# Layer 3's up products from seven half products of 256 tokens in place of eight

## The edit

Layer 3 joins the layers whose pairs, but for the first three, are seven half products. Its halves are of 256 tokens, so the width becomes a function of the layer (`half_width`) where it was the constant 384. Nineteen pairs are changed: 4 in the first chunk, 7 and 8 in the others. Ahead of the first of them the sums and differences of the token halves are made (`turned`, `turned_high`, `turned_low`), for which the normed input is kept whole in float32 (`kept`, `whole`), and the down products of each chunk begin with a pair (`down_pair`). The tiles of the down products' input get other places.

```diff
--- before.py
+++ after.py
@@ -22,7 +22,7 @@
 FT = FF // P
 CHUNKS = ((5, 4, 4, 4, 5), (7, 7, 8), (5, 4, 4, 4, 5), (7, 7, 8))
 LAST = [len(c) - 1 for c in CHUNKS]
-HALVED = (0, 2)
+HALVED = (0, 2, 3)
 TAIL_AT = 4
 WIDE_DOWN = (0, 4, 4, 3)
 EARLY = [(3, v) for v in range(16)]
@@ -304,12 +304,12 @@
         self.top = split
         self.XF = t("XF", [P, 3, 4, Q])
         self.top = stage + 12 * 1024
-        self.D1 = t("D1", [P, 2, 8, S], F32R)
-        self.top = stage + 12 * 1024
-        self.D3 = t("D3", [P, 8, 2, T], F32R)
-        tiles = [self.D2 if l in HALVED else self.D3 if segments(l) == ALL else self.D1 for l in range(4)]
-        self.DH = [d[:, 0, :, :] if d is self.D1 else d[:, :, 0, :] for d in tiles]
-        self.DL = [d[:, 1, :, :] if d is self.D1 else d[:, :, 1, :] for d in tiles]
+        self.D1 = t("D1", [P, 8, 2, S], F32R)
+        self.top = split + 18 * 1024
+        self.D4 = t("D4", [P, 8, 2, S], F32R)
+        tiles = self.D2, self.D1, self.D2, self.D4
+        self.DH = [d[:, :, 0, :] for d in tiles]
+        self.DL = [d[:, :, 1, :] for d in tiles]
         self.top = stage + 60 * 1024
         self.TF = t("TF", [P, KT, T])
         self.top = wide
@@ -477,9 +477,14 @@
     return M.SQ4[k - 4] if tag == "1b" else M.WK[k % 2]
 
 
-def half_banks(ps, s):
-
-    return [bank(ps, b)[:, 0:Q] for b in ((0, 1, 2), (5, 4, 3))[s]]
+def half_width(l):
+
+    return segments(l)[-1][1] // 2
+
+
+def half_banks(ps, s, q):
+
+    return [bank(ps, b)[:, 0:q] for b in ((0, 1, 2), (5, 4, 3))[s]]
 
 
 def gate_place(ps, jj):
@@ -814,12 +819,14 @@
 
         up, nj, c0 = FIRST["up", l, ch], CHUNKS[l][ch], start(l, ch)
         js = range(plain(l, ch), nj)
-        moving = {1: (HH[:, 0:4, 0:Q], HL[:, 0:4, 0:Q]), 2: (HH[:, 4:8, 0:Q], HL[:, 4:8, 0:Q]),
-                  3: (HH[:, 4:8, Q:T], HL[:, 4:8, Q:T]), 4: (HH[:, 0:4, Q:T], HL[:, 0:4, Q:T]),
-                  5: (M.XH[:, 0], M.XL[:, 0]), 6: (M.XH[:, 1], M.XL[:, 1]), 7: (M.XH[:, 2], M.XL[:, 2])}
+        hw = half_width(l)
+        n = 2 * hw
+        moving = {1: (HH[:, 0:4, 0:hw], HL[:, 0:4, 0:hw]), 2: (HH[:, 4:8, 0:hw], HL[:, 4:8, 0:hw]),
+                  3: (HH[:, 4:8, hw:n], HL[:, 4:8, hw:n]), 4: (HH[:, 0:4, hw:n], HL[:, 0:4, hw:n]),
+                  **{5 + x: (M.XH[:, x, :, 0:hw], M.XL[:, x, :, 0:hw]) for x in range(3)}}
         for j, i in halves_order(l, ch):
             jj, key, s = c0 + j, (up + 2 * j, i), side(l, j, nj)
-            A, E, F = half_banks(PS, s)
+            A, E, F = half_banks(PS, s, hw)
             PE.wait_ge(*on("w_lo", key))
             if ch == 0 and j == js[0] and i in (4, 5, 6, 7):
                 PE.wait_ge(*on("t_lo", (l, {5: 0, 6: 1, 7: 2, 4: 3}[i])))
@@ -850,9 +857,9 @@
             dst = {2: E, 7: F, 4: F}.get(i, A)
             hi, lo = moving[i]
             for k in range(4):
-                for n, (w, h) in enumerate(((WH, hi), (WH, lo), (WL, hi))):
-                    mm = PE.matmul(dst, w(key)[:, k * P:(k + 1) * P], h[:, k, :], start=(k == 0 and n == 0 and i in (1, 2, 7)),
-                                   stop=(k == 3 and n == 2), skip_group_check=True)
+                for step, (w, h) in enumerate(((WH, hi), (WH, lo), (WL, hi))):
+                    mm = PE.matmul(dst, w(key)[:, k * P:(k + 1) * P], h[:, k, :], start=(k == 0 and step == 0 and i in (1, 2, 7)),
+                                   stop=(k == 3 and step == 2), skip_group_check=True)
             mm.then_inc(*on.up("product", key))
 
     def feed_forward(l):
...
@@ -1415,33 +1423,33 @@
             if i == 1:
                 AC.wait_ge(*on("d_lo", (l, ch, j - 2) if j > 1 else (l, ch - 1, CHUNKS[l][ch - 1] - 1 - side(l, j, nj))))
             AC.wait_ge(*on("product", (up + 2 * j, i)))
-            dst = {1: HF[:, 0:Q], 6: SG[:, 0:Q], 5: SG[:, Q:T], 3: HF[:, Q:T]}[i]
+            dst = {1: HF[:, 0:hw], 6: SG[:, 0:hw], 5: SG[:, hw:2 * hw], 3: HF[:, hw:2 * hw]}[i]
             AC.activation(dst, A, COPY).then_inc(*on.up("kept", (l, c0 + j, i)))
 
...
@@ -1457,7 +1465,7 @@
                 refill(FIRST["down", l, ch])
             if ch == 0 and q == 2:
                 turned_high(l, 3)
-            if ch == 0 and i == 1 and j == js[1]:
+            if ada is not None and ch == 0 and i == 1 and j == js[1]:
                 AC.wait_ge(*on("cb_load", ada))
                 AC.activation(M.CB[:, :, :], M.CB[:, :, :], ACT.Silu).then_inc(*on.up("cb", ada))
             if l == 0:
@@ -2150,20 +2158,23 @@
 
         tag = f"{l}b"
         VE.wait_ge(*on("h_whole", (tag, 1, 3 if n == 0 else KT - 1)))
-        dst, a, b = ((M.XF[:, 0], M.TF[:, 0:4, Q:T], M.TF[:, 0:4, 0:Q]), (M.X2[:, :, :], M.TF[:, 4:8, Q:T], M.XF[:, 0]),
-                     (M.XF[:, 2], M.TF[:, 4:8, Q:T], M.TF[:, 0:4, Q:T]),
-                     (M.TF[:, 4:8, 0:Q], M.TF[:, 4:8, 0:Q], M.X2[:, :, :]))[n]
+        hw = half_width(l)
+        first, second = slice(0, hw), slice(hw, 2 * hw)
+        X1, X2, X3 = M.XF[:, 0, :, first], M.X2[:, :, first], M.XF[:, 2, :, first]
+        dst, a, b = ((X1, M.TF[:, 0:4, second], M.TF[:, 0:4, first]), (X2, M.TF[:, 4:8, second], X1),
+                     (X3, M.TF[:, 4:8, second], M.TF[:, 0:4, second]), (M.TF[:, 4:8, first], M.TF[:, 4:8, first], X2))[n]
         if n in (1, 3):
             VE.wait_ge(*on("t_raw", (l, n // 2)))
         VE.tensor_tensor(dst, a, b, ALU.subtract).then_inc(*on.up("t_raw", (l, n)))
 
     def turned_low(l, n):
 
+        hw = half_width(l)
         VE.wait_ge(*on("t_hi", (l, n)))
         if n == 3:
-            dst, src, hi = HL[:, 0:4, Q:T], M.TF[:, 4:8, 0:Q], HH[:, 0:4, Q:T]
+            dst, src, hi = HL[:, 0:4, hw:2 * hw], M.TF[:, 4:8, 0:hw], HH[:, 0:4, hw:2 * hw]
         else:
-            dst, src, hi = M.XL[:, n], M.X2[:, :, :] if n == 1 else M.XF[:, n], M.XH[:, n]
+            dst, src, hi = M.XL[:, n, :, 0:hw], M.X2[:, :, 0:hw] if n == 1 else M.XF[:, n, :, 0:hw], M.XH[:, n, :, 0:hw]
         VE.tensor_tensor(dst, src, hi.bitcast(F32), ALU.subtract).then_inc(*on.up("t_lo", (l, n)))
 
     def weight_sum(u, i):
@@ -2187,7 +2198,8 @@
 
         up, nj, c0 = FIRST["up", l, ch], CHUNKS[l][ch], start(l, ch)
         js, order, segs = range(plain(l, ch), nj), halves_order(l, ch), segments(l)
-        slots = ada_slots(l)
+        hw = half_width(l)
+        slots = ada_slots(l) if ada is not None else {}
 
         def ahead(n):
             j, i = order[n]
...
```

More of the change, by code:

```diff
@@ L1393, in turned_high @@
             AC.wait_ge(*on("product", FIRST["up", l, 0] + 2 * plain(l, 0) - 1))
-            dst, src = HH[:, 0:4, Q:T], M.TF[:, 4:8, 0:Q]
+            dst, src = HH[:, 0:4, hw:2 * hw], M.TF[:, 4:8, 0:hw]
         else:
-            dst, src = M.XH[:, n], M.X2[:, :, :] if n == 1 else M.XF[:, n]
+            dst, src = M.XH[:, n, :, 0:hw], M.X2[:, :, 0:hw] if n == 1 else M.XF[:, n, :, 0:hw]
         AC.activation(dst, src, COPY).then_inc(*on.up("t_hi", (l, n)))
@@ L1401, in halves @@
         up, nj, c0 = FIRST["up", l, ch], CHUNKS[l][ch], start(l, ch)
-        js, order = range(plain(l, ch), nj), halves_order(l, ch)
+        js, order, hw = range(plain(l, ch), nj), halves_order(l, ch), half_width(l)
         def ahead(n):
@@ L1409, in place @@
             s = side(l, j, nj)
-            return M.WK[2 * s], M.WK[2 * s + 1], half_banks(PS, s)
+            return M.WK[2 * s], M.WK[2 * s + 1], half_banks(PS, s, hw)
         def keep(j, i):
@@ L1417, in keep @@
             AC.wait_ge(*on("product", (up + 2 * j, i)))
-            dst = {1: HF[:, 0:Q], 6: SG[:, 0:Q], 5: SG[:, Q:T], 3: HF[:, Q:T]}[i]
+            dst = {1: HF[:, 0:hw], 6: SG[:, 0:hw], 5: SG[:, hw:2 * hw], 3: HF[:, hw:2 * hw]}[i]
             AC.activation(dst, A, COPY).then_inc(*on.up("kept", (l, c0 + j, i)))
         def silu(j, h):
-            SG = place(j)[0][:, h * Q:h * Q + Q]
+            SG = place(j)[0][:, h * hw:h * hw + hw]
             AC.wait_ge(*on("joined", (l, c0 + j, 7 if h else 4)))
@@ L1429, in high @@
             AC.wait_ge(*on("up_half", (l, c0 + j, h)))
-            AC.activation(M.DH[l][:, j, h * Q:h * Q + Q], place(j)[1][:, h * Q:h * Q + Q], COPY).then_inc(
+            AC.activation(M.DH[l][:, j, h * hw:h * hw + hw], place(j)[1][:, h * hw:h * hw + hw], COPY).then_inc(
                 *on.up("d_hi", (l, c0 + j, h)))
@@ L1434, in middle @@
             AC.wait_ge(*on("joined", (l, c0 + j, 4)))
-            AC.activation(PS[3][:, 0:T], place(j)[0][:, :], COPY, scale=M.CW[:, l - 2, c0 + j, 1:2]).then_inc(
+            AC.activation(PS[3][:, 0:2 * hw], place(j)[0][:, 0:2 * hw], COPY, scale=M.CW[:, l - 2, c0 + j, 1:2]).then_inc(
                 *on.up("conv_mid", (l, c0 + j)))
@@ L1439, in conv_silu @@
             AC.wait_ge(*on("gate_taken_conv", (l, c0 + j)))
-            AC.activation(place(j)[0][:, :], PS[3][:, 0:T], ACT.Silu).then_inc(*on.up("gate_silu", (l, c0 + j)))
+            AC.activation(place(j)[0][:, 0:2 * hw], PS[3][:, 0:2 * hw], ACT.Silu).then_inc(*on.up("gate_silu", (l, c0 + j)))
         def conv_high(j):
```

(14 more changed lines are left out.)

## What the kernel has to compute

```python
def dwconv3(x, w):
    xp = jnp.pad(x, ((0, 0), (1, 1), (0, 0)))
    return xp[:, :-2] * w[0] + xp[:, 1:-1] * w[1] + xp[:, 2:] * w[2]

def conv_ffn(h, w_up, conv_w, w_down):
    up = h @ w_up                      # 1024 -> 2 x 2816
    a, b = up[..., :D_FF_2], up[..., D_FF_2:]
    return (jax.nn.silu(dwconv3(a, conv_w)) * b) @ w_down
...
    x = x + gt2 * conv_ffn(modulate_2(rmsnorm(x, g2), sh2, sc2), w_up, ffn_conv, w_down)
```

## Where the time went without the edit

| what | before |
|---|---|
| time, median of 3 runs | 3353.87 us (3353.28 to 3359.15) |
| the profiled execution's own time | 3353.61 us |
| its span in the profile | 3352.3 us |
| TensorE (PE) busy, matmuls | 3231.7 us, 96%, 17758 |
| weight loads of TensorE (PEld) | 2760.4 us, 82% |
| VectorE (DVE) busy | 2186.6 us, 65% |
| ScalarE (ACT) busy | 1393.3 us, 42% |
| GpSimd (POOL) busy | 221.2 us, 7% |
| DMA | 335.44 MB, mean 100 GB/s |

### Its profile

One profiled execution on the slowest core, in us unless ns is written; L12 is line 12 of the kernel. 1 busy time (PEld: TensorE's weight loads), 2 busy tenths in 40 slices (PEclk: granted clock), 3 DMA queues, 4 the chain that ended last, 5 costly groups with the idle time before them and its releaser, 6 DMA issues. The chain is left out here.

```text
span 3352.3 us, 44987 instructions
## 1 busy us (share of the span) xinstructions
PE 3231.7 (96%) x17758; PEld 2760.4 (82%) x17758; DVE 2186.6 (65%) x3614; ACT 1393.3 (42%) x2242; POOL 221.2 (7%) x337
## 2 busy tenths in 40 slices
PE   7998999999999999999999999989999999999998
PEld 5787789999978888878888886879999987688887
DVE  5678877888665545558788466476777855654444
ACT  5578253333444324342223345353333443542332
POOL 0001100000000000003111000100000010010001
PEclk9999999999999999999999999999999999999999
DMA  6300324444221221225664211123333231122232
GB/s 255 126 10 2 126 73 131 144 132 145 89 91 50 97 78 49 86 77 199 203 201 167 85 45 51 38 70 114 113 108 106 83 104 56 44 88 94 95 101 76
DMA packets 99699, 335.44 MB, mean 100 GB/s; under 512 B 11985, under 2 KB 16881, under 8 KB 96673
## 3 DMA queue, kind: packets, MB, share of 16 engines
q1 hardware_dynamic: 77936, 252.63, 22.3%
q0 software_dynamic: 21552, 79.93, 7.4%
HBM read 330.42 MB, written 2.10 MB: 99 GB/s over the span
## 5 line engine op out<-in xcount | busy, mean ns | idle before, releaser
L1250 ACT ACTIVATE WH<-WR 128x1024 fp32r<-128x1024 f32 (+3 forms) x516 | 443.2, 863 | 901.2 <-PE PS L642 666.9
L1870 DVE TENSOR_TENSOR WL<-WR,WH 128x1024 fp32r<-128x1024 f32 (+3 forms) x516 | 507.8, 986 | 445.8 <-ACT WH L1250 444.7
L642 PE MATMUL PS<-HH,WH 128*128 128x512 f32 x1608 | 543.3, 372 | 8.6 <-DVE WK L2329 3.3
L642 PE MATMUL PS<-HH,WL 128*128 128x512 f32 x1608 | 539.3, 369 | 0.0
L642 PE MATMUL PS<-HL,WH 128*128 128x512 f32 x1608 | 538.3, 369 | 0.0
L642 PE MATMUL PS<-D,WH 128*128 128x512 f32 x1648 | 420.8, 360 | 1.1 <-DVE D L2353 0.9
L642 PEld LDWEIGHTS PS<-HH,WH 128*128 128x128 f32 x1608 | 280.4, 189 | 68.3 <-issue 8.1
L642 PEld LDWEIGHTS PS<-HL,WH 128*128 128x128 f32 x1608 | 279.0, 188 | 53.1 <-issue 1.0
L642 PEld LDWEIGHTS PS<-HH,WL 128*128 128x128 f32 x1608 | 279.2, 188 | 51.7
L642 PEld LDWEIGHTS PS<-D,WH 128*128 128x128 f32 x1648 | 275.6, 188 | 52.3 <-DVE D L2353 2.8
L642 PE MATMUL PS<-D,WL 128*128 128x512 f32 (+1 forms) x824 | 257.2, 360 | 0.0
(11 more groups left out here) (385 smaller groups left out, 6070.3 us busy)
## 6 DMA issues: line engine op xcount, KB each, us to landing
WR<-in_win SPq DMA_DIRECT2D x176, 512.0 KB, 3.5
AT<-in_adat POOLq DMA_DIRECT2D x144, 512.0 KB, 3.9
WR<-in_wret SPq DMA_DIRECT2D x64, 512.0 KB, 3.7
WR<-in_zin SPq DMA_DIRECT2D x36, 512.0 KB, 3.5
WR<-in_wdn SPq DMA_DIRECT2D x32, 448.0 KB, 3.4
WR<-in_wdn SPq DMA_DIRECT2D x48, 256.0 KB, 2.6
WR<-in_wdn SPq DMA_DIRECT2D x32, 320.0 KB, 2.9
AR<-in_ada SPq DMA_DIRECT2D x8, 1024.0 KB, 18.9
```

What stands on the lines that cost most here:

```text
L642: mm = PE.matmul(dst[:, a:b], w(u)[:, k * P:(k + 1) * P], h[:, k, a:b], start=(k == 0 and i == 0), stop=(k == nk - 1 and i == 2))
L1250: AC.activation(M.hi(u), M.raw(u), COPY).then_inc(*on.up("w_hi", u))
L1870: VE.tensor_tensor(M.lo(u), M.raw(u), M.hi(u).bitcast(F32), ALU.subtract).then_inc(*on.up("w_lo", u))
```

## Timing with the edit

Run time went up by 1.1%.

The kernel became slower: 3390.99 us (3389.78 to 3716.29, 4 runs) against 3355.21 us (3353.28 to 3359.15, 4 runs), ratio 1.0106 with a 95% interval of 1.0092 to 1.012. That is 36 us more, outside the predicted range.

What follows compares the result with a forecast made beforehand. TensorE bounds layer 3's feed-forward before the change, VectorE the halved pairs after it. A saving of 7.6 us against about 4 us of fixed costs gives about 4 us less net: 3350 us, range 3338 to 3364.

Steps and rivals of the forecast that it cites:

- TensorE's gain: Layer 3's halved pairs: 84 matmuls of 256 columns take 9.8 us a pair instead of 10.95, freeing 22 us over 19 pairs.
- VectorE's work as the new bound: In layer 3's halved pairs VectorE needs 10.3 us a pair, above TensorE's 9.8, and becomes the bound.
- The bubbles: Some idle gaps from VectorE's sources arriving in strict order: a halved pair at 10.55 us, saving 7.6 us over 19 pairs.
- the strongest way to the other side: Evictions, joins and refills bind three engines: 11.1 us a halved pair, kernel about 3361 us; no chance of its own given.
- The cost ahead of the halved pairs: Token-half sums and whole input copies before the first halved pair, plus VectorE's backlog at three chunk ends: about 4 us together.

## Review

### Why the prediction was wrong

**The main cause.** With halves of 256 tokens, TensorE's share of a pair falls to 10.1 us, while VectorE's work on a pair doubles, to 10.6 us where the pairs run steadily, since the work on the weights (four sums, seven low parts, 512 elements each) doesn't shrink with the tokens. VectorE became the engine that sets the pace, and in the fixed order of the engines it also waits 2.2 us a pair for ScalarE, which had itself waited for VectorE. A halved pair took 12.4 us on average, where a plain one took 10.9; 19 pairs gave +28.5 us of the 37 that the two profiles put to the change. With VectorE's sums and low parts of the weights over an eighth of their elements, in all halved pairs but the first, and nothing else changed, the pairs took 10.1 us and the kernel 3348.84 us, below the 3356.53 us of the kernel before in the same session; as changed it took 3390.99.

**TensorE's gain: there, but smaller.** It was forecast that 84 matmuls of 256 columns take 9.8 us where 48 of 512 took 10.95. Between waits they start 0.12 us apart, with VectorE out of the way a pair took 10.1, and the plain pair took 10.88. That is 15 us over 19 pairs, for the 22 forecast.

**VectorE's work as the new bound: right.** It was forecast at 10.3 us a pair from an operation on 512 elements every 0.60 us; it is busy 10.2 on average and 10.6 in a steady pair. The Trainium skill, "VectorE: DVE Perf Modes", section "The TRN2 errata", gives such an fp32 tensor_tensor as (N + 151)/0.96 ns, 691 for 512 elements. The trace agrees with that as a duration (0.68 to 0.69 us); what counts for a full engine is the distance of the starts, 0.60 to 0.61 us here.

**The bubbles: the step that failed.** The prediction put a pair at 10.55 us, 0.25 above VectorE's work, as "some bubbles". The waits were 2.2 us, and the pair took 12.4: over 19 pairs that is 35 of the 40 us between the forecast and the measured time. The pattern stands in the code: twice a pair ScalarE does something that waits for VectorE, and right behind it the high part that VectorE needs next. One such round trip costs ScalarE's two instructions (0.3 + 0.6 us) with VectorE idle, the other its three (0.6 + 0.3 + 0.6 us) less the 0.6 us that VectorE has left to do. With another order on ScalarE that takes one of the two out and shortens the other to 0.71 us, at the same work, VectorE's round (from one pair to the next) fell from 12.96 to 11.64 us and the kernel to 3373.71 us. That shows the cause for 1.3 of the 2.2 us; for the rest it is read from the trace. This was the case that the prediction named as the strongest way to the other side ("bind the three engines so closely"), but there with 11.1 us a pair instead of 12.4.

**The cost ahead of the halved pairs: mis-sized.** The sums of the token halves, the whole copies of the input and the ends of the chunks were forecast at 4 us together; the ends cost nothing (the down products took 0.4 us less), but the first three pairs cost 8.9. Of it 7.4 stand in one place: the sums of the token halves and their high parts are queued in front of the convolution that frees a bank, TensorE waits 4.48 us, and at the clock it is then granted, 0.53 over 5.8 us, it loses another 2.6.

**Why layer 2 can have it.** There the halves are of 384 tokens. Four halved pairs of it, in the kernel before, took 59.5 us of which VectorE was busy 46.2:

```profile
2409.20:2468.70 59.50, 58.61 (x338) 58.19 (x338) 46.23 (x76) 29.09 (x52) 0.53 (x1) 1.00 0.22 72
```

A pair costs TensorE 14.9 us and VectorE 11.6, so VectorE's round trips fit in the slack: TensorE stood idle 0.9 us in all four. As plain pairs they would take about 16.3 us each, an estimate from layer 3's 10.88 us with half as many tokens again. In layer 3 the same work on the weights meets 10.1. This comparison is read from the trace; no run varied it.

**What stays open.** Cutting the weight sums alone took 1.6 us of VectorE's busy time from a pair and gave back 1.2; why not all of it wasn't followed wait by wait. The cost ahead of the first halved pair was read from the trace and not varied.

### What to carry to other kernels

A scheme that trades matrix work for work on the weights has a part that scales with the tokens and a part that doesn't; before making the side that holds the tokens narrower, set the fixed part on each helper engine against the new, shorter time of TensorE. When a helper engine in a fixed order comes within a few per cent of the bound, count its round trips with the others, one by one: each place where engine B does something for A right behind something that waits for A adds B's instructions to A's round. And when such an order is changed, look at what is now queued behind the slowest producer, since one long wait of TensorE can cost more than three short ones: 1.89 us in one piece came with a round of 13.57 us, 2.31 us in three with one of 12.96.

### What the runs showed of the hardware

The granted clock of TensorE didn't follow the sum of its idle time. As changed, three waits of 0.56, 0.60 and 1.15 us in a pair of 13 us left it at 1.00. With ScalarE's high parts of the weights always first there was one wait of 1.89 us in a pair of 13.57 us, less idle time in all, and after it the clock was granted at 0.50, the 1.2 GHz level, for over 3 us: matmuls of 256 columns then started 0.21 us apart for 0.118. Nor did it follow the length of one wait alone. Of 14 waits of 1.7 us or more in that kernel's halved pairs, 12 came just ahead of such a stretch; the first two of the first chunk, of 1.68 and 2.07 us, did not. What decides it stays open. By the starts a stretch costs about 1.5 us, the twelve some 18 us of TensorE's time, and that kernel took 3400.02 us. The Trainium skill, "TensorE: Matmul & The Clock Gate", section "HAM oscillation — how this bites in real kernels", describes such a cycle for a kernel that waits 3 to 5 us for data between bursts of matmuls, with a stretch at the lower level after each wait. The trace agrees on the cycle, with 13.6 us from one such stretch to the next in a row of pairs, but here waits of 1.9 us were followed by one.

A wait of TensorE also costs more than the idle time printed at it: 44 waits with 35.0 us of idle time in the 19 pairs stand against 43.3 us that vanished with them, and at a single wait the starts show 0.16 us on top, and 0.07 at the next matmul.
